# RWKV pipeline: work at a head pair's change moved to other slots, and PSUM banks chosen by age

**Profile.** How to read it: one execution, slowest core, us unless ns; L and a number is a source line. 1 busy time by engine, 2 the same in 40 slices (tenths; PEclk the granted TensorE clock), 3 DMA queues, 4 the chain that set the end, 5 groups by cost and what they waited for, 6 DMA issues and landing times.

```text
span 2942.0 us, 68097 instructions
## 1 busy us (share of the span) xinstructions
PE 2649.7 (90%) x30092; PEld 1585.9 (54%) x30092; DVE 1198.3 (41%) x3073; ACT 988.2 (34%) x2108; POOL 28.5 (1%) x58
## 2 busy tenths in 40 slices
PE   8988888898987889999999888989898788999997
PEld 2555555555554555555555555556555455555554
DVE  2354445544366343211124554555436644321112
ACT  2334433443345353200014444444334534320000
POOL 0000000000000000000000000000000000000000
PEclk9999999999998999999999999999998899999998
DMA  8101101011100000222321000000010000012221
GB/s 305 44 31 47 45 31 46 31 46 36 62 24 27 30 8 22 95 72 65 90 88 38 17 25 24 22 21 25 24 46 24 27 24 15 22 45 65 72 81 61
DMA packets 35924, 141.33 MB, mean 48 GB/s; under 512 B 4592, under 2 KB 4624, under 8 KB 35248
## 3 DMA queue, kind: packets, MB, share of 16 engines
q1 hardware_dynamic: 31968, 115.82, 12.3%
q0 software_dynamic: 3664, 21.14, 2.1%
HBM read 129.97 MB, written 6.98 MB: 47 GB/s over the span
## 4 chain that ended last, share of the span: by engine, by line
PE 78%; ACT 9%; DVE 9%; issue 3%; DMA 1%; POOL 0%; SPq 0%; ACTq 0%; DVEq 0%
PE psum L556 74%; PE psum L559 4%; DVE tmp L1518 2%; ACT tmp L1485 1%; DVE tmp L1510 1%; DVE tmp L1507 1%; ACT tmp L1209 1%; ACT acts L1209 1%; ACT L1204 1%; DMA ring<-units 1%; DVE tmp L1607 1%; DVE tmp L1514 1%; ACT tmp L1349 0%; ACT L1200 0%; ACT tmp L1200 0%
## 5 line engine op out<-in xcount | busy, mean ns | idle before, releaser
L556 PE MATMUL psum<-hT,ring 128*128 128x128 f32 (+1 forms) x3904 | 1198.6, 451 | 14.2 <-DVE hT L1515 7.6
L556 PEld LDWEIGHTS psum<-hT,ring 128*128 128x128 f32 x3904 | 585.0, 194 | 373.1 <-issue 345.4
L556 PE MATMUL psum<-tmp 64*32 64x32 f32 (+7 forms) x9984 | 589.0, 251 | 68.5 <-DVE tmp L1510 24.2
L556 PEld LDWEIGHTS psum<-tmp 64*32 64x32 f32 (+4 forms) x9984 | 449.6, 138 | 196.5 <-issue 72.6
L1209 ACT ACTIVATE acts<-psum 128x128 f32<-128x128 f32 (+4 forms) x378 | 121.1, 334 | 560.7 <-PE psum L556 560.6
L556 PEld LDWEIGHTS psum<-acts 32*32 32x32 f32 (+2 forms) x12480 | 143.0, 107 | 246.3 <-issue 90.7
L1209 ACT ACTIVATE tmp<-psum 128x512 f32<-128x512 f32 (+6 forms) x366 | 183.9, 504 | 261.3 <-PE psum L559 216.7
L556 PE MATMUL psum<-acts 32*32 32x32 f32 (+2 forms) x12480 | 184.2, 195 | 67.1 <-ACT acts L1209 26.6
L556 PE MATMUL psum<-acts,ring 128*128 128x512 f32 (+1 forms) x768 | 210.8, 434 | 0.0
L559 PE MATMUL psum<-con_sb,tmp 128*128 128x128 f32 x760 | 131.2, 290 | 78.5 <-DVE tmp L1510 30.8
L1510 DVE TENSOR_TENSOR tmp<-tmp,psum 128x640 f32<-128x640 f32 x32 | 26.3, 821 | 375.4 <-ACT tmp L1497 205.9
(11 more groups left out here) (159 smaller groups left out, 1991.2 us busy)
## 6 DMA issues: line engine op xcount, KB each, us to landing
ring<-units SPq DMA_DIRECT2D x218, 512.0 KB, 3.6
small_sb<-small POOLq DMA_DIRECT2D x2, 3072.0 KB, 11.8
hT<-xT POOLq DMA_DIRECT2D x1, 2560.0 KB, 12.7
tmp<-xT POOLq DMA_DIRECT2D x8, 320.0 KB, 4.6
x_keep<-hT POOLq DMA_DIRECT2D x8, 320.0 KB, 4.8
tmp<-x_keep POOLq DMA_DIRECT2D x8, 320.0 KB, 3.4
yT<-acts POOLq DMA_DIRECT2D x8, 320.0 KB, 3.2
new_rw<-tmp POOLq DMA_DIRECT2D x8, 128.0 KB, 2.0
```

The source lines that it names most:

```text
L556: return nc.tensor.matmul(out, lhsT, rhs, start=start, stop=stop, skip_group_check=True)
```

**Starting point.**

| | before |
|---|---|
| median of 3 runs | 2945.21 us (2937.94 to 2951.93) |
| profiled execution: time, span | 2943.83 us, 2942.0 us |
| TensorE busy | 2649.7 us (90%) |
| weight loads busy | 1585.9 us (54%) |
| VectorE busy | 1198.3 us (41%) |
| ScalarE busy | 988.2 us (34%) |
| mean granted TensorE clock | 0.967 of full speed |
| chain that ended last | TensorE 78%, ScalarE 9%, VectorE 9%, issue 3% |

**Computes.**

```python
kk = (k * k_k).astype(F32)
kk = kk / jnp.maximum(jnp.sqrt(jnp.sum(kk * kk, -1, keepdims=True)), 1e-12)
...
def step(s, inp):
    r_t, w_t, k_t, v_t, kk_t, a_t = inp
    sa = jnp.einsum('bhij,bhj->bhi', s, -kk_t)
    s = (s * w_t[:, :, None, :] + sa[..., None] * (kk_t * a_t)[:, :, None, :]
         + v_t[..., None] * k_t[:, :, None, :])
    return s, jnp.einsum('bhij,bhj->bhi', s, r_t)
...
o = outs[0] + outs[1]
mu = jnp.mean(o, -1, keepdims=True)
var = jnp.mean(jnp.square(o - mu), -1, keepdims=True)
o = (o - mu) * lax.rsqrt(var + RW_GN_EPS)
o = o * ln_g + ln_b
bonus = jnp.sum(r * k * r_k, -1, keepdims=True) * v
o = o + bonus
```

**Change tried.** A bank is now chosen by age: among those not held, the one (or the pair) whose youngest member was taken or released longest ago; a release counts as use. The key norm of the next pair moves from step 3 of a pair (slots 2, 3, 10 and 12) to step 2 (VectorE in slot 9, TensorE and VectorE in slot 11, ScalarE in slot 12), with its last product in step 3, slot 9. The bonus product moves from slot 6 to slot 9. The tail's means move from slot 5 to 8, the variance sum and its root from slot 8 to 12, and the tail's last four operations from slot 11 into the next step's slot 9 (for the last pair, behind the loop). In `prep` the three operations that write the key factors move from slot 5 to slot 6, which is behind the T32 additions of that slot's rounds.

```diff
--- before.py
+++ after.py
@@ -449,21 +449,28 @@
         emptied = {"act": act_e, "dve": dve_e}
 
 
-        book = {"at": 0, "last": [None] * 8, "held": set()}
+        book = {"clock": 0, "age": [0] * 8, "last": [None] * 8, "held": set()}
 
         def ticket(pe, key, banks, by):
 
 
-            at = book["at"]
-            while at + banks > 8 or any(b in book["held"] for b in range(at, at + banks)):
-                at = (at + 1) % 8
+            free = [at for at in range(9 - banks) if not any(b in book["held"] for b in range(at, at + banks))]
+            at = min(free, key=lambda at: sorted(book["age"][at:at + banks], reverse=True))
             for old, o_by in dict.fromkeys(o for o in book["last"][at:at + banks] if o):
                 for engine in o_by.split():
                     pe.wait_ge(emptied[engine].sem, emptied[engine][old])
             book["last"][at:at + banks] = [(key, by)] * banks
-            book["at"] = (at + banks) % 8
+            book["clock"] += 1
+            book["age"][at:at + banks] = [book["clock"]] * banks
             values["at", key] = at
             return at * 512
+
+        def release(at, banks=1):
+
+            book["clock"] += 1
+            for b in range(at // 512, at // 512 + banks):
+                book["held"].discard(b)
+                book["age"][b] = book["clock"]
 
         def place(key):
 
@@ -615,7 +622,7 @@
                 last = mm(psum[0:2, at:at + 512], sc[:, k, :], grown["w"][:, k % 2, :], k == 0, k == KT - 1)
                 if k == KT - 1:
                     last.then_inc(filled.sem, filled.mark(("modrow", l, j)))
-                    book["held"].discard(at // 512)
+                    release(at)
                 elif k % 2 == 1:
                     last.then_inc(used.sem, used.mark((l, 4 * j + k // 2)))
 
@@ -632,7 +639,7 @@
                     last = wide(at, grown["item_w"][:, k, :], hT[:, k, :], k == 0, k == KT - 1)
                     if k == KT - 1:
                         last.then_inc(filled.sem, filled.mark(key))
-                        book["held"] -= {at // 512, at // 512 + 1}
+                        release(at, 2)
 
             def project_parts(l, it, tiles):
 
@@ -650,7 +657,7 @@
                         for j in range(KT):
                             last = mm(psum[:, at:at + TP], w[:, j, :], hT[:, j, TS:T], j == 0, j == KT - 1)
                         last.then_inc(filled.sem, filled.mark(key))
-                        book["held"].discard(grown["item_at"] // 512)
+                        release(grown["item_at"])
 
             def mod_turn(l, j):
 
@@ -919,16 +926,16 @@
                                 last = mm(psum[half(h), so + 256 + P * d:so + 256 + P * d + P], K[:, 2 + d, half(h)],
                                           gbuf(q, "ArbT")[:, 2 * d + h, :], False, True)
                         last.then_inc(filled.sem, filled.mark(("SO", l, p, s)))
-                        book["held"].discard(so // 512)
+                        release(so)
 
                 def tail(p, j):
 
-                    if j == 5:
+                    if j == 8:
                         pe.wait_ge(dve_rkr.sem, dve_rkr[l, p])
                         head_sums(("bonus", l, p), item("r", p), "dve")
                         pe.wait_ge(dve_e.sem, dve_e[("SO", l, p, 4)])
                         head_sums(("omean", l, p), o_sum[p % 2], "dve")
-                    elif j == 8:
+                    elif j == 12:
                         pe.wait_ge(dve_osq.sem, dve_osq[l, p])
                         head_sums(("ovar", l, p), t_ys, "act")
 
@@ -955,7 +962,7 @@
                             chain(q - 1, j)
                         if q + 1 < len(STEPS) and j == 3:
                             prep(q + 1)
-                        if q % 5 == 3 and q // 5 + 1 < PAIRS and j == 3:
+                        if q % 5 == 2 and q // 5 + 1 < PAIRS and j == 11:
                             key_norm(q // 5 + 1)
                         if q and q % 5 == 0:
                             tail(q // 5 - 1, j)
@@ -1383,9 +1390,9 @@
                             rounds(q, j)
                         if q + 1 < len(STEPS):
                             prep(q + 1, j)
-                        if q % 5 == 3 and q // 5 + 1 < PAIRS and j == 10:
+                        if q % 5 == 2 and q // 5 + 1 < PAIRS and j == 12:
                             key_norm(q // 5 + 1)
-                        if q and q % 5 == 0 and j == 8:
+                        if q and q % 5 == 0 and j == 12:
                             rstd(("ovar", l, q // 5 - 1), t_sw, 1.0 / 64, 1).then_inc(act_ors.sem, act_ors.mark(l, q // 5 - 1))
                         beat()
 
@@ -1581,19 +1588,19 @@
                     ins.then_inc(dve_step.sem, dve_step.mark())
                     dve.wait_ge(dve_step.sem, dve_step.n)
 
-                def key_norm(p, j):
-
-                    if j == 2:
+                def key_norm(p, part):
+
+                    if part == 0:
                         dve.wait_ge(act_e.sem, act_e[(l, "k", p)])
                         if p:
                             dve.wait_ge(act_e.sem, act_e[(l, "k", p, "rest")])
                         step(ts(kn[p % 2], item("k", p), v("k_k", p)))
                         mul(t_ys, kn[p % 2], kn[p % 2]).then_inc(dve_kksq.sem, dve_kksq.mark(l, p))
-                    elif j == 3:
+                    elif part == 1:
                         dve.wait_ge(filled.sem, filled[("kkss", l, p)])
                         at = place(("kkss", l, p))
                         ts(t_ys, psum[:, at:at + T], 1e-24, op0=ALU.max).then_inc(dve_e.sem, dve_e.mark(("kkss", l, p)))
-                    elif j == 12:
+                    else:
                         dve.wait_ge(act_rn.sem, act_rn[l, p])
                         step(mul(kn[p % 2], kn[p % 2], t_ys))
 
@@ -1616,6 +1623,7 @@
                             ins = ttn(w_z[:, z + 1, :], w_z[:, z, :], w_z[:, z + 1, :],
                                       ALU.subtract if d == 0 else ALU.add)
                         ins.then_inc(dve_yz.sem, dve_yz.mark(l, q))
+                    elif j == 6:
                         dve.wait_ge(act_e.sem, act_e[("za", l, p, s)])
                         mul(both(q, B_), two_tiles(kn[p % 2], s), w_a)
                         step(ts(both(q, K_), w_a, v("k_a", p), omka[:, p:p + 1], ALU.mult, ALU.add))
@@ -1780,7 +1788,7 @@
                         stt3(t_kk, psum[:, at:at + T], -1.0 / 64, o_sum[p % 2], ALU.mult, ALU.add).then_inc(dve_e.sem, dve_e.mark(("omean", l, p)))
                         dve.wait_ge(dve_e.sem, dve_e[("omean", l, p)])
                         mul(t_ys, t_kk, t_kk).then_inc(dve_osq.sem, dve_osq.mark(l, p))
-                    elif j == 11:
+                    else:
                         dve.wait_ge(act_ors.sem, act_ors[l, p])
                         step(mul(t_kk, t_kk, t_sw))
                         step(ts(t_kk, t_kk, v("ln_g", p), v("ln_b", p), ALU.mult, ALU.add))
@@ -1806,9 +1814,9 @@
                         elif it[0] != "mod" and k == KT - 1:
                             gates_parts(it)
 
-                for j in (2, 3, 12):
-                    key_norm(0, j)
-                for j in (5, 7):
+                for part in range(3):
+                    key_norm(0, part)
+                for j in (5, 6, 7):
                     prep(0, j)
                 for q in range(len(STEPS) + 1):
                     for j in range(SLOTS):
@@ -1820,13 +1828,16 @@
                             first_state(q // 5)
                         if q + 1 < len(STEPS):
                             prep(q + 1, j)
-                        if q % 5 == 3 and q // 5 + 1 < PAIRS:
-                            key_norm(q // 5 + 1, j)
-                        if q % 5 == 4 and j == 6:
+                        if q // 5 + 1 < PAIRS:
+                            for part, at in enumerate(((2, 9), (2, 11), (3, 9))):
+                                if (q % 5, j) == at:
+                                    key_norm(q // 5 + 1, part)
+                        if q % 5 == 4 and j == 9:
                             bonus(q // 5)
-                        if q and q % 5 == 0:
+                        if q and q % 5 == 0 and j == 8 or q > 5 and q % 5 == 1 and j == 9:
                             tail(q // 5 - 1, j)
                         beat()
+                tail(PAIRS - 1, SLOTS)
                 if l + 1 < DEPTH:
                     mod_columns(l + 1, MOD_GROUPS - 1)
                 dve.wait_ge(s_sto, 16 * (l * 4 + 4))
```

**Effect.** New time over old: 0.9754, so faster.

The changed kernel takes 2877.31 us (median of 4 runs, 2875.28 to 2878.06) against 2948.57 us before on the same chip (2937.94 to 2951.94): ratio 0.9754, 95% interval 0.9738 to 0.9771.

The account below looks back on a forecast made before the run. TensorE, busy for 90% of the span, was taken to bound the kernel. Gains of 12, 14, 14 and 5 us (45), less 10 at the layer ends and 4 for late copies, net about 31 us: 2914 us, range 2892 to 2936.

Parts of the forecast that it names:

- the banks' term: TensorE's waits for VectorE to empty the states' bank, 11.0 and part of 10.0 us: choice by age takes some 14 us.
- the slots' net term: All moved work in the RWKV steps: gains of 12, 14 and 5 us, losses of 10 and 4 us, 17 us net.
- The price at the layers' ends: Last pair's variance sum moves to slot 12 with little to hide it: about 5 us of wait per layer, 10 us lost.
- The tail's 14 us: Six tails' roots on ScalarE inside the pipeline, about 2.3 us of TensorE wait each, hidden by slot 12: 14 us gained.
- The key norm's 12 us: Key norm's root on ScalarE in slot 10, ahead of copies TensorE needs: about 12 of 17.2 us of waits gained.
- the 4 us charged for late copies behind slot 12: A few copies that come late after slot 12: perhaps 4 us lost.
- The key factors' 5 us: Key factors placed after the T32 addition rather than ahead of it: perhaps 5 us gained.

**Why the prediction was wrong in size.**

It forecast 31 us less and 71 us came (the ratio's interval makes 68 to 77 us). The direction was right, and so was what goes, short waits of TensorE: its idle time fell by 55.8 us. Of the 40 us that were missed, the banks' term makes 19, and the slots, forecast at 17 net (12, 14 and 5 us gained, 10 and 4 lost) and measured at 37, the other 20.

- **The main cause has two halves of like size, which add.** With the banks chosen by age alone the kernel took 2921.13 us, 33 us less than the kernel before on that chip (ratio 0.9889); with the new slots and the old ring of banks 2916.19 us, 37 us less (ratio 0.9875). Together with both, 71 us. At one granted clock, 0.965, each half is some 30 us.
- **The step that failed first is the banks' term, 14 us, where 33 were measured (27 to 38).** The prediction took two thirds of two waits of TensorE, 11.0 and 10.0 us, on VectorE's reading of the states' bank, and let the rest stay. All of both went, 18 waits; in the one followed in the timeline the operands were there 2.7 us before the product, whose bank was still being read. A third row, 9.7 us on banks of gate products, was left out of the sum and fell to 2.6 us. Only 7.5 us came back, as waits on VectorE's additions. The profiled executions account for 21 us. Most of the rest goes with the clock: the profiled execution of the kernel before was granted 0.967, the seven beside the kernel with the banks by age 0.963 to 0.966, and 0.001 of it goes with 2 to 3 us. The Trainium skill (PSUM — Partial Sum Buffer, "PSUM bank collisions raise a hardware error") says why such a wait can't just be left out: when two engines access the same 32 partitions of a bank at the same time, the hardware holds neither back but raises an error. No run here shows that.
- **The second miss is the slots' net term, 17 us, where 37 were measured.** Put back one at a time in the changed kernel, the key norm costs 12 us, the tail 3, the key factors 4 and the bonus 6, some 25 us, and only the first is clear of the spread. In TensorE's idle time of the profiled executions the four make 12.8, 5.5, 9.2 and 3.5 us, 31.0 of the 31.7 us that the slots take off the kernel with the banks by age, so they nearly add. In time that step is 40 us by the ratios (0.9889 to 0.9754); beside the idle time TensorE's busy time is shorter by 12.9 us for the same products, at a granted clock of 0.969 against 0.965. How far the clock rose because of the slots is not shown.
- **The price at the layers' ends was 10 us, and 3.0 were measured.** The last pair's variance sum did move behind the last beat, as said. But the projection that TensorE still has there was taken for a short one, and it runs 8.92 us, so of the 11.8 us from the sum to the last memset 1.38 us were waited in the first layer and 1.6 in the second.
- **The tail's 14 us were too much.** Put back alone, its root costs TensorE 8.9 us of waits. With the layers' ends the tail was forecast at 14 less 10, 4 us, and putting it back cost 3 us by the ratios, not resolved, and 5.5 us of idle time: about right, but by two errors that cancel, which is luck. That slot 12 hides a root was right: it still takes 4.1 us there, and no row of TensorE waits on it. The two table loads in it are 1.28 us each in the trace. The Trainium skill (ScalarE: Activation LUTs, "What ACT_TABLE_LOAD costs") gives 1283 ns for a load, and the trace agrees; of the further 1380 ns of drain it states for a switch the rows show none, since the load starts at 285.99, 0.02 us behind a copy that ended at 285.97, and the activation at 287.28, 0.01 us behind the load's end at 287.27.
- **The key norm's 12 us were right.** Put back alone in its old slots it costs 12 us by the ratios (0.9796 against 0.9754, the intervals apart), and the wait behind its root is 11.8 us longer. The six steps that lost it became 27.0 us shorter, but the six that took it 8.5 us longer, about 7 us of it the sums themselves, and the other 26 steps 7.2 us longer, for a cause not shown; the 4 us charged for late copies behind slot 12 can't be told apart in that. A gain can look twice its size when one reads only the steps that a thing has left.
- **The key factors' 5 us were near what was measured, 4 us by the ratios, not resolved, and 9.2 us of idle time, but not by the reckoning.** Moving them takes 19.1 us of waits off the T32 addition (one of those to the inverse), and some 10 us come back at the products of slots 9 and 10, since VectorE reaches the copies that slot 10 needs as late as before (21.1 us into the step against 20.8). The prediction had no such term.
- **Left out of the sum was the bonus:** put back, it costs 6 us by the ratios, not resolved, 3.5 us of idle time, and 1 or 5 us when executions at the same clock, 0.971 or 0.969, are compared. What it is worth stays open.

**What to carry to other kernels.**

Where several engines hand small products round a chain, read for each wait which of its conditions came last: a product whose operands were ready waits for its buffer, and such waits can go with a better choice of buffer, at no cost in work. Here both rows of them went whole, 21 us, and 7.5 us came back as waits on data. Moving an instruction on an in-order engine gains only if nothing behind its new place is needed sooner; look at the next product that the other engine asks for, and add up the steps it joins as well as those it leaves. When a wait is priced by what is left to hide it, take the length of that work from its own row.

**What the runs showed of the hardware.**

The spread of one kernel's executions mostly follows the clock that TensorE was granted. The kernel before took 2945.58 us at a mean granted clock of 0.966 and 2958.61 us at 0.962; the kernel with the old bonus slot 2877.81 us at 0.971 and 2891.3 us at 0.965. That is 2 to 3 us for 0.001, as much as the smaller parts of this change are worth, so four executions of a kernel could not resolve them. It is not the whole spread: with the key factors in their old slot the kernel took 2887.57 us at 0.970 and 2883.83 us at 0.968.

A part of the gain comes with the clock. In the profiled pair its mean loss is 0.033 of 2942.0 us before and 0.031 of 2876.1 us after, 97 and 89 us, so about 8 us of the 66. The pair is close in clock: the kernel before had 0.962 to 0.966 in the fourteen executions beside the experiments, 0.964 on average, and the changed kernel 0.971 in its other three. By the same working, 0.036 of 2952 us against 0.0295 of 2877 us, 106 and 85 us, an estimate for the medians is up to 20 of the 71 us. Whether the clock rose because TensorE waits less is not shown. The two GLA stages have a mean granted clock of 0.89 both before and after, so for part of them it stood at its lower level, 1.2 in place of 2.4 GHz; TensorE is busy there for 82 to 83% of the time. The RWKV steps of the first layer went from 0.98 to 0.99, and TensorE's busy share in them from 89 to 93%:

```profile
110.00:725.20 615.20, 549.46 (x9382) 330.99 (x9381) 299.04 (x955) 246.12 (x679) 1.64 (x3) 0.98 0.11 39
```

for the kernel before (stretch, length, busy time and number of instructions of TensorE, weight loads, VectorE, ScalarE and GpSimd, granted clock, share and rate of the DMA), and for the changed kernel

```profile
112.40:693.00 580.60, 542.02 (x9382) 327.68 (x9381) 300.99 (x955) 246.12 (x680) 1.65 (x3) 0.99 0.12 41
```

with the same 9382 products in 34.6 us less.
